# Latent-attention projections in rounded and residual parts, with the residual stream parked in memory meanwhile

## The chip, the cores and the metric

One core of a Trainium2 chip runs the whole program. The metric is the device time of one execution in microseconds; the median of a few runs is compared. A profiled execution gives the trace from which all rows below come, with its own time beside the median.

## What is computed

The reference runs two layers of a decoder over a prompt (1024 tokens and 16 meta tokens) and a sample group (8 sequences of 4 new tokens, each with 2048 cached ones). Layer 0 mixes tokens by multi-head latent attention, layer 1 by RWKV-7; each is followed by a squared-ReLU feed-forward part. The change lies in layer 0:

```python
a = h @ w_qkv_a
c_q = rmsnorm(a[..., :Q_LORA], q_a_norm)
c_kv = rmsnorm(a[..., Q_LORA:Q_LORA + KV_LORA], kv_a_norm)
k_pe = rope(a[..., Q_LORA + KV_LORA:][:, :, None, :], pos)[:, :, 0]
q = (c_q @ w_q_b).reshape(B, T, MLA_HEADS, QK_NOPE + QK_ROPE)
q_pe = rope(q[..., QK_NOPE:], pos)
```

All is f32, with D_MODEL 1024, Q_LORA 384, KV_LORA 256, 8 heads of 128 + 64 query columns and 128 value columns. Prompt and sample tokens stand side by side, T = 1072 tokens, as columns; features lie on the partitions.

## The kernel before

The program is written engine by engine, with semaphores between them and every address in the local memory set by hand. The residual stream `hT` (8 tiles of 128 features by 1072 tokens) stays in local memory throughout layer 0. A large arena holds all else, at hand-made places.

Layer 0 goes through these stages. Tokens are turned into `hT` and normed; TensorE projects them down, in f32, to the query latent `cq` (3 feature tiles), the key and value latent `ckv` (2 tiles) and the raw rotary key. Norms of the latents follow on ScalarE (squares, roots) and VectorE (reciprocals, products). TensorE then turns `ckv` and the rotary key into rows by token, which ScalarE copies into `ctok` for the outputs. All engines meet (`meet`).

The heads come in four pairs. For a pair SP loads four pieces of weights (`load_pair`: `wq`, `wqp` for the rotary queries, `wkv`), all counted by one semaphore. TensorE makes the raw rotary queries of both heads (`raw_queries`), rotates them (`rotated`), and projects queries and keys of one head in three pieces of 384, 384 and 304 tokens (`project`, line 797), all of it in f32 (`product`). ScalarE rounds queries and keys to the rounded form (fp32r) and VectorE subtracts, so that scores are made from high and low parts, five matmuls each. Each head walks through ten query blocks (`for n in range(NQ + 3)`): scores on TensorE, maxima and scaling on VectorE, exponentials on ScalarE, turned probabilities on TensorE, values on TensorE for two blocks at a time. At n = 0, 2 and 3 TensorE also makes value rows (`value_rows`, line 811) from `ckv` and `wkv`. At n = 10, 11 and 12 of a pair's first head the second head is projected; at those of the second head the next pair's raw queries, rotation and first head are.

SP in the meantime gathers the cached pages of the sample group into scratch memory, 32 pages (64 transfers) between two pairs; only after a gather, and once the weights of the pair before are used up, does it load the next pair's weights. After the heads the engines meet again. SP then loads the sample sequences' pages (`load_seq`: four pieces of 640 KB each), three sequences into three buffers at once, then the values' weights `wv`, and each later sequence when a buffer is used up. After the eight sequences the output projection is added to `hT`, quarter of the tokens by quarter (`adds` in `feed`, VectorE).

`round_s` counts the roundings, and GpSimd waits on it by number for the second half of the rotated queries' split. In the tables, line 650 is every ordinary matmul, 658 every turn by TensorE, 2283 ScalarE's `take` (a copy out of a bank), 3031 VectorE's.

Of the kernel before, what the change touches and what calls it, by code (L numbers as in the profile page):

```python
# [57 lines left out]
DVE_HEADS = 44  # L58
# [40 lines left out]

HEADS_AT = {"q_hi": 31328, "q_lo": 31328 + T, "k_hi": 31328 + 2 * T, "k_lo": 31328 + 3 * T, "k2_hi": 37696, "k2_lo": 37696 + T}  # L100
# [116 lines left out]
def program(nc, A, O):  # L217
    ctx = ExitStack()
    with ctx:
# [52 lines left out]
        q2 = [exact(f"q2_{hh}", hh * T, T) for hh in range(2)]  # L272
        with ExitStack() as place:
# [42 lines left out]
        oT = m(KT, T)  # L316
        cq = m(3, T)
        ckv = m(2, T)
        kraw = m(T)
        kfull = m(T)  # L320
        qlat = m(3, DB, H * DS)
        wqp = m(512)[:, 0:384].rearrange("p (k n) -> p k n", k=3)
# [15 lines left out]
        m2 = Carve(m.at)  # L338
        wq = m2(3, 384)
        wkv = m2(2, 512)  # L340
# [215 lines left out]
        wq_s, wq_used, wkv_used = sem("w_q_loaded"), sem("w_q_used"), sem("w_kv_used")  # L556
# [85 lines left out]
        def _(pe):  # L642
# [4 lines left out]
            wq_t, wkv_t, prob_t = Tally(wq_s), Tally(wkv_used), Tally(prob_s)  # L647
# [149 lines left out]
            def project(hh, p, when):  # L797
                at, w = PIECES[p]
                product(rv, lambda j: wq[:, j, hh * 192:hh * 192 + NOPE], lambda j: cq[:, j, at:at + w], 3, w=w)
                product(rv, lambda j: wkv[:, j, hh * 256:hh * 256 + NOPE], lambda j: ckv[:, j, at:at + w], 2, w=w)  # L800
                mark["projected"][when, hh, p] = rv.filled.n

            def two_heads(last):
                when = "last" if last else "loop"
                for hh in range(2):
# [5 lines left out]
                    def value_rows(t0, n):  # L811
                        b = ra.bank()
                        for t in range(n):
                            for k in range(2):
                                ins = mm(b[0:QT, t * VH:(t + 1) * VH], ckv[:, k, (t0 + t) * QT:(t0 + t + 1) * QT],
                                         wkv[:, k, hh * 256 + NOPE:(hh + 1) * 256], k == 0, k == 1)
# [50 lines left out]
                    for n in range(NQ + 3):  # L867
# [23 lines left out]
            raw_queries()  # L891
            rotated(0)
            for p in range(3):
                project(0, p, "first")
            split_t = [Tally(turned_s), Tally(second_s)]
            with pe.Fori(0, H // 2 - 1) as i:
# [5 lines left out]
                wq_t.enter(i, 64)  # L902
# [7 lines left out]
                wq_t.leave(H // 2 - 1)  # L910
# [3131 lines left out]
```

## Time and profile before

| | us |
|---|---|
| median of 3 runs | 3307.57 |
| lowest and highest | 3305.08, 3314.09 |
| profiled execution | 3305.95 |
| its span on the core | 3304.1 |

| Engine | busy us | share of the span |
|---|---|---|
| TensorE matmul | 3176.3 | 96% |
| VectorE | 1840.6 | 56% |
| ScalarE | 1333.0 | 40% |
| GpSimd | 1204.4 | 36% |

The times of rows are microseconds from the span's start. TensorE's matmuls are pipelined, so the step from one start to the next is its pace, not the duration of one; an f32 matmul stands as two records, a rounded one as one. A row of the timeline merges neighbours of one kind (x18), and its bracket gives idle time before it and who ended that.

### The profile page before, as it was taken

The page shows a single profiled execution, that of the slowest core. Times are in us where ns is not written, and L with a number is a line of the kernel's source. Part 1 is how long each engine was busy: PE and PEld are TensorE (multiplying, and loading weights), DVE is VectorE, ACT ScalarE, POOL GpSimd, SP SyncE. Part 2 cuts the span into 40 slices and gives each one's busy share as a digit, 9 for nine tenths or more (in the row PEclk, how much of TensorE's full clock was granted, in tenths as well). Part 3 has the DMA queues.
Part 4 walks back from the last instruction along what each step waited for, and adds up shares of the span by engine and source line. Part 5 has one row for each costly group of instructions (what it writes and reads, how often), then busy time and mean ns, then how long its engine had stood idle before and what let it go on. Part 6 is the DMA issues. An engine that isn't in the chain of part 4 may idle for free.

```text
span 3304.1 us, 69890 instructions
## 1 busy us (share of the span) xinstructions
PE 3176.3 (96%) x25744; PEld 2883.2 (87%) x25744; DVE 1840.6 (56%) x3139; ACT 1333.0 (40%) x2785; POOL 1204.4 (36%) x841
## 2 busy tenths in 40 slices
PE   8999999999999999999999999999999999999998
PEld 6688887687999999997999887877788899999998
DVE  3466663216544478757303377777734644457885
ACT  2244445512444533322213365566521354443332
POOL 0000000010766777731222222223213276677771
PEclk9999999999999999999999999999989999999999
DMA  3122224500444544432213201110152155454442
GB/s 112 43 79 66 69 74 147 179 13 20 151 157 157 184 133 142 133 109 69 90 53 114 99 14 34 33 40 27 31 170 51 46 164 157 157 184 141 140 141 77
DMA packets 306260, 330.39 MB, mean 100 GB/s; under 512 B 54350, under 2 KB 287745, under 8 KB 305954
## 3 DMA queue, kind: packets, MB, share of 16 engines
q1 hardware_dynamic: 300178, 308.64, 29.4%
q0 software_dynamic: 5904, 19.21, 1.8%
q8 instruction: 132, 2.16, 0.3%
q14 instruction: 46, 0.38, 0.0%
HBM read 232.05 MB, written 116.16 MB: 105 GB/s over the span
## 4 chain that ended last, share of the span: by engine, by line
PE 71%; DVE 8%; issue 6%; POOL 5%; PEld 3%; ACT 3%; SPq 2%; DMA 1%; DVEq 0%; POOLq 0%; PEldq 0%; ACTq 0%
PE bank L650 67%; PE bank L658 4%; PEld bank L650 3%; POOL wloA L2066 2%; POOL arena L2066 2%; DVE arena L3579 1%; SPq L1753 1%; DVE hT L3650 1%; POOL wloS L2066 1%; POOL table L2066 1%; SPq L1694 0%; SPq L1748 0%; DVE arena L3039 0%; DVE fb L3284 0%; DVE arena L3596 0%
## 5 line engine op out<-in xcount | busy, mean ns | idle before, releaser
L650 PE MATMUL bank<-arena 128*32 128x128 f32 (+18 forms) x7390 | 949.5, 317 | 37.5 <-DVE hT L3650 12.9
L650 PEld LDWEIGHTS bank<-arena 128*128 128x128 f32 (+9 forms) x7390 | 737.1, 166 | 223.0 <-issue 37.5
L2283 ACT COPY arena<-bank 128x512 f32<-128x512 f32 (+14 forms) x527 | 235.0, 484 | 627.8 <-PE bank L650 427.9
L2066 POOL TENSOR_TENSOR arena<-arena 128x512 f32<-128x512 f32 x120 | 164.9, 1374 | 605.0 <-PE bank L650 376.6
L2506 ACT ACTIVATE whiS<-arena 128x512 fp32r<-128x512 f32 x180 | 112.9, 627 | 406.8 <-POOL arena L2066 391.1
L2066 POOL TENSOR_TENSOR wloA<-arena,whiA 128x512 fp32r<-128x512 f32 x180 | 261.6, 1469 | 13.2 <-ACT whiA L2503 13.2
L2066 POOL TENSOR_TENSOR wloS<-arena,whiS 128x512 fp32r<-128x512 f32 x180 | 239.6, 1345 | 49.1 <-ACT whiS L2506 49.1
L3445 DVE TENSOR_TENSOR hT<-hT,bank 128x536 f32<-128x536 f32 x280 | 197.4, 706 | 80.6 <-PE bank L650 80.1
L658 PE MATMUL bank<-table,arena 128*128 128x128 f32 (+5 forms) x1422 | 181.4, 269 | 29.6 <-DVE arena L3159 13.1
L650 PE MATMUL bank<-hiT,whiS 128*128 128x268 f32 x768 | 199.2, 288 | 6.5 <-DVE loT L3284 3.7
L3289 DVE TENSOR_TENSOR arena<-std,bank 128x268 f32<-128x268 f32 x192 | 80.3, 431 | 219.2 <-PE bank L650 207.6
L658 PEld LDWEIGHTS bank<-table,arena 128*128 128x128 f32 (+5 forms) x1422 | 146.5, 135 | 55.4 <-issue 40.7
L3051 DVE TENSOR_TENSOR hT<-hT,bank 128x268 f32<-128x268 f32 (+2 forms) x112 | 52.2, 472 | 221.6 <-PE bank L650 221.1
L2059 POOL TENSOR_TENSOR q<-arena,q 64x1072 fp32r<-64x1072 f32 x4 | 9.8, 2461 | 440.8 <-ACT q L2371 440.8
L3386 DVE TENSOR_TENSOR arena<-arena 128x268 f32<-128x268 f32 x224 | 139.4, 662 | 41.4 <-ACT arena L2544 39.5
L650 PEld LDWEIGHTS bank<-hiT,whiS 128*128 128x128 f32 x768 | 145.7, 190 | 7.6 <-DVE loT L3284 4.4
L3530 DVE SCALAR_TENSOR_TENSOR x_mix<-arena,prm 128x384 f32<-128x384 f32 (+1 forms) x72 | 45.5, 704 | 169.3 <-PEq L1148 169.0
L2136 POOL TENSOR_TENSOR w_lo<-arena,w_hi 128x2048 fp32r<-128x2048 f32 x12 | 56.8, 4736 | 215.7 <-ACT w_hi L2681 215.7
L650 PE MATMUL bank<-hi,whiA 128*128 128x268 f32 x512 | 132.2, 287 | 3.3 <-DVE fb L3284 3.3
L650 PE MATMUL bank<-loT,whiS 128*128 128x268 f32 x512 | 132.2, 287 | 0.0
L650 PE MATMUL bank<-fb,whiS 128*128 128x268 f32 x512 | 131.8, 287 | 0.0
L650 PE MATMUL bank<-fb,whiA 128*128 128x268 f32 x512 | 131.6, 286 | 0.0
(320 smaller groups left out, 8533.1 us busy)
## 6 DMA issues: line engine op xcount, KB each, us to landing
u_scratch<-arena SPq DMA_DIRECT2D x480, 134.0 KB, 1.9
arena<-in_ffn_w_up SPq DMA_DIRECT2D x64, 512.0 KB, 4.1
arena<-u_scratch SPq DMA_DIRECT2D x56, 536.0 KB, 5.1
arena<-in_ffn_w_down SPq DMA_DIRECT2D x112, 256.0 KB, 4.2
arena<-u_scratch SPq DMA_DIRECT2D x56, 402.0 KB, 5.8
arena<-past_scratch SPq DMA_DIRECT2D x32, 640.0 KB, 7.0
past_scratch<-in_cache_kv_latent SPq DMA_DIRECT2D x128, 128.0 KB, 2.4
past_scratch<-in_cache_k_rope SPq DMA_DIRECT2D x128, 32.0 KB, 2.2
```

What stands on the lines that cost most here:

```text
L650: return pe.matmul(out, lhsT, rhs, start=first, stop=last, skip_group_check=group)
L658: return pe.transpose(out, src, ident[0:rows, 0:rows])
L1753: sp.dma_start(dst, src).then_inc(gather_s, 16)
L2066: return pool.tensor_tensor(out, a, b, op)
L2136: pool.tensor_tensor(w_lo[par][:, :, :], w_raw[par][:, :, :], w_hi[par][:, :, :].bitcast(F32), ALU.subtract).then_inc(wlo_s, 1)
L2283: lane.do(act.copy(dst, b if view is None else view(b)), ring.drained)
L2506: ins = act.activation(hi[name][:, :, :], s2t if name == "S2" else lo32[name], ACT.Copy)
L3051: lane.do(dve.tensor_tensor(hT[:, k, at:at + w], hT[:, k, at:at + w], b[:, 0:w], ALU.add), ring.drained)
L3289: dve.tensor_tensor(out, to, (BV, BA)[s][CHAIN[i]][:, 0:TS], ALU.add).then_inc(to_dve_b[layer].sem, 1)
L3386: dve.tensor_tensor(f.us[q, s], f.us[a, s], f.us[b, s], op).then_inc(diff_b[layer].sem, 1)
L3445: ins = dve.tensor_tensor(to[i], to[i], made, ALU.add)
L3530: ins = dve.scalar_tensor_tensor(out=x_mix[:, k, at:at + w], in0=DX[:, k, at:at + w], scalar=prm[:, k, R_MU + row:R_MU + row + 1], in1=nT[ ...
```

## The change

Latents and weights of the heads' projections are split into a rounded (high) and a remaining (low) part, and each f32 matmul of `raw_queries`, `project` and `value_rows` becomes three rounded ones: high by high, high by low, low by high. The low parts take the places of the f32 values; the high parts need room, and get that of `hT`. So the residual is stored to scratch memory as soon as it is there and loaded back in four quarters between the second and the third sequence's pages. The 32 columns of the new sample tokens, which the sample scores need in f32, are copied aside (`ckv_new`).

On TensorE:

```diff
+            def projection(w_hi, w_lo, x_hi, x_lo, n, w):
+                b = rv.bank()
+                for k in range(n):
+                    mm(b[:, 0:w], w_hi(k), x_hi(k), k == 0, False)
+                    mm(b[:, 0:w], w_hi(k), x_lo(k), False, False)
+                for k in range(n):
+                    ins = mm(b[:, 0:w], w_lo(k), x_hi(k), False, k == n - 1)
+                rv.done(ins)
-            def raw_queries():
-                wq_t.expect(64)
-                pe.wait_ge(wq_s, wq_t.value())
+            def raw_queries(n):
+                lo_t.expect(n)
+                pe.wait_ge(lo_s, lo_t.value())
                 for at, w in PIECES:
-                    product(rv, lambda j: wqp[:, j, :], lambda j: cq[:, j, at:at + w], 3, w=w)
+                    projection(lambda j: wqp_hi[:, j, :], lambda j: wqp_lo[:, j, :],
+                               lambda j: cq_hi[:, j, at:at + w], lambda j: cq_lo[:, j, at:at + w], 3, w)
                             for k in range(2):
-                                ins = mm(b[0:QT, t * VH:(t + 1) * VH], ckv[:, k, (t0 + t) * QT:(t0 + t + 1) * QT],
-                                         wkv[:, k, hh * 256 + NOPE:(hh + 1) * 256], k == 0, k == 1)
+                                mm(out, ckv_hi[:, k, rows], wkv_hi[:, k, v], k == 0, False)
+                                mm(out, ckv_hi[:, k, rows], wkv_lo[:, k, v], False, False)
+                            for k in range(2):
+                                ins = mm(out, ckv_lo[:, k, rows], wkv_hi[:, k, v], False, k == 1)
-            raw_queries()
+            raw_queries(4)
             rotated(0)
+            lo_t.expect(5)
+            pe.wait_ge(lo_s, lo_t.value())
```

`project` changes in the same way. On SP:

```diff
+            sp.wait_ge(a_drained, 10)
+            sp.wait_ge(v_drained, 10)
+            sp.dma_start(h_d[:, :], hx[:, :]).then_inc(early_put, 16)
...
             load_seq(0, range(3, 4))
             load_seq(1)
+            sp.wait_ge(early_put, 16)
+            for q in range(4):
+                load_hidden(q)
             load_seq(2)
```

On ScalarE, ahead of its copies into `ctok`, behind the meeting, and in the second head of a pair:

```diff
+            act.wait_ge(early_put, 16)
+            act.wait_ge(wq_s, wq_t.value())
+            rounded(wqp_hi, wqp)
+            for p, (at, w) in enumerate(PIECES):
+                act.wait_ge(norm_s, 7 + p)
+                rounded(cq_hi[:, :, at:at + w], cq[:, :, at:at + w])
             for t in range(NQ + 1):
...
             meet(act, here)
+            rounded(wkv_hi, wkv)
+            for at, w in PIECES:
+                rounded(ckv_hi[:, :, at:at + w], ckv[:, :, at:at + w])
+            rounded(wq_hi, wq)
...
+                        if hh == 1 and not last and n == 7:
+                            wq_t.expect(64)
+                            act.wait_ge(wq_s, wq_t.value())
+                            rounded(wqp_hi, wqp)
+                        if hh == 1 and not last and n == 8:
+                            rounded(wq_hi, wq)
+                        if hh == 1 and not last and n == 9:
+                            rounded(wkv_hi, wkv)
```

In a step of the second head these stand behind the copies of turned probabilities of step n - 2 and ahead of the exponentials of step n. On VectorE:

```diff
+            rounded()
+            rest(wqp_lo[:, :, :], wqp, wqp_hi)
+            for at, w in PIECES:
+                rounded()
+                rest(cq_lo[:, :, at:at + w], cq[:, :, at:at + w], cq_hi[:, :, at:at + w])
             meet(dve, here)
...
+                        if hh == 1 and not last and n == 7:
+                            rounded()
+                            rest(wqp_lo[:, :, :], wqp, wqp_hi)
+                        if hh == 1 and not last and n == 8:
+                            rounded()
+                            rest(wq_lo[:, :, :], wq, wq_hi)
+                        if hh == 1 and not last and n == 9:
+                            split_w_kv()
...
             take_raw_queries()
+            split_w_kv()
+            for at, w in PIECES:
+                rounded()
+                rest(ckv_lo[:, :, at:at + w], ckv[:, :, at:at + w], ckv_hi[:, :, at:at + w])
+            rounded()
+            rest(wq_lo[:, :, :], wq, wq_hi)
             rotated(0)
```

Here `rounded` waits for ScalarE's next rounding and `rest` subtracts; `split_w_kv` does so in four instructions. In a step they stand behind the maxima of step n and the scaling of step n - 1. In `adds`, VectorE waits for the quarter of the residual that it adds to. GpSimd's waits by number on `round_s` and the count of VectorE's ordered operations change with the new ones.

## Rows read from the trace of the kernel before

**Rows 1.** Busy time by stage, columns PE, PEld, DVE, ACT, POOL, clock, DMA share, GB/s.
```profile
161.00:505.00 344.00, 329.85 (x2119) 287.12 (x2120) 223.84 (x567) 149.14 (x367) 7.39 (x3) 1.00 0.25 72
...
30.00:35.00 5.00, 5.00 (x18) 3.08 (x18) 4.96 (x8) 2.17 (x2) 0.00 (x0) 1.00 0.01 3
```

**Rows 2.** Timeline (start, us, engine, line, operation), f32 products and value rows.
```profile
58.63 0.56 DVE L3031 COPY arena<-bank 128x384 f32<-128x384 f32 x1 [4.60 <-PE bank L650]
...
63.79 0.56 DVE L3031 COPY arena<-bank 128x384 f32<-128x384 f32 x1 [4.60 <-PE bank L650]
...
163.32 1.91 PE L650 MATMUL bank<-arena 128*104 128x128 f32 x16
...
164.99 0.43 PE L650 MATMUL bank<-k_hi,q_hi 128*104 128x416 f32 x1
```

**Rows 3.** Timeline of TensorE, rounded matmuls of 384 and of 104 columns.
```profile
1546.02 0.34 PE L650 MATMUL bank<-x_hi,w_lo 128*128 128x384 f32 x1
1546.20 0.34 PE L650 MATMUL bank<-x_hi,w_hi 128*128 128x384 f32 x1
...
167.10 0.25 PE L650 MATMUL bank<-k_hi,q_lo 128*104 128x104 f32 x1
167.19 0.25 PE L650 MATMUL bank<-k_hi,q 128*104 128x104 f32 x1
```

**Rows 4.** Timeline, the stage ahead of the heads.
```profile
135.69 5.83 ACT L2283 COPY arena<-bank 104x320 f32<-104x320 f32 x11
...
140.62 1.43 DVE L3039 SCALAR_TENSOR_TENSOR arena<-arena,prm,std 128x304 f32<-128x304 f32 x3
...
142.30 5.64 PE L650 MATMUL bank<-arena 128*128 128x384 f32 x18 [1.24 <-DVEq L630]
...
148.49 1.27 DVE L3075 TENSOR_TENSOR arena<-arena 128x1072 f32<-128x1072 f32 x1
...
160.86 0.43 PE L650 MATMUL bank<-k_hi,q_hi 128*104 128x416 f32 x1 [1.05 <-DVE k_lo L3123]
```

**Rows 5.** Timeline of ScalarE, one pass over 1152 columns.
```profile
118.10 1.16 ACT L2308 ACTIVATE arena<-arena 128x1152 f32<-128x1152 f32 x1
```

**Rows 6.** Timeline, the second pair: its first scores, its end, the next pair's scores.
```profile
260.82 0.43 PE L650 MATMUL bank<-k_hi,q_hi 128*104 128x416 f32 x1
...
332.30 0.83 ACT L2283 COPY arena<-bank 104x416 f32<-104x416 f32 x2 [0.44 <-PE bank L658]
...
336.93 0.42 ACT L2283 COPY arena<-bank 104x312 f32<-104x312 f32 x1 [2.88 <-PE bank L658]
...
337.87 0.59 DVE L3144 COPY arena<-bank 104x416 f32<-104x416 f32 x1 [0.72 <-PE bank L650]
...
338.46 6.85 PE L650 MATMUL bank<-arena 128*128 128x384 f32 x26
...
339.69 0.55 DVE L3159 TENSOR_SCALAR arena<-arena 104x624 f32<-104x624 f32 x1
...
359.09 0.43 PE L650 MATMUL bank<-k_hi,q_hi 128*104 128x416 f32 x1
```

**Rows 7.** Timeline, the second pair's weights: the load's issue, TensorE's wait.
```profile
233.37 1.49 SPq L1694 DMA_DIRECT2D arena<-in_mla_w_q_b  x3
...
240.12 6.92 PE L650 MATMUL bank<-arena 128*128 128x384 f32 x26 [1.50 <-DMA arena<-in_mla_w_kv_b]
```

**Rows 8.** Third sequence: transfers 545 to 549; landing (issue 544.2, us last); first use.
```profile
DMA packets 1186, 1.48 MB, mean 369 GB/s; under 512 B 33, under 2 KB 1186, under 8 KB 1186
...
arena<-past_scratch SPq DMA_DIRECT2D x1, 640.0 KB, 11.5
...
565.57 1.51 PE L658 MATMUL bank<-table,arena 128*128 128x128 f32 x12
```

**Rows 9.** A gap on TensorE, and the stage behind it (columns as rows 1).
```profile
1519.49 6.70 PE L650 MATMUL bank<-arena 128*128 128x304 f32 x18 [3.59 <-DVE arena L3039]
...
1519.70:1523.10 3.40, 3.40 (x8) 2.22 (x8) 3.40 (x3) 0.00 (x0) 0.00 (x0) 0.50 0.00 0
```

More of the change, by code:

```diff
@@ L97 @@
     at["dn_hi"] = [at["w"][2 * n] for n in (2, 3, 4, 5)]
+LATENTS_AT = {"cq": 17152, "ckv": 20368, "wqp": 25424, "wq": 28080, "wkv": 29232}
 HEADS_AT = {"q_hi": 31328, "q_lo": 31328 + T, "k_hi": 31328 + 2 * T, "k_lo": 31328 + 3 * T, "k2_hi": 37696, "k2_lo": 37696 + T}
@@ L272, in program @@
         q2 = [exact(f"q2_{hh}", hh * T, T) for hh in range(2)]
+        cq_lo, ckv_lo = exact("cq_lo", LATENTS_AT["cq"], 3, T), exact("ckv_lo", LATENTS_AT["ckv"], 2, T)
+        wqp_lo, wq_lo, wkv_lo = [exact(f"{name}_lo", LATENTS_AT[name], *dims)
+                                 for name, *dims in (("wqp", 3, P), ("wq", 3, 384), ("wkv", 2, 512))]
+        cq_hi, ckv_hi = x_hi[:, 0:3, :], x_hi[:, 3:5, :]
+        xf, at = x_hi[:, :, :].rearrange("p k t -> p (k t)"), 5 * T
+        wq_hi, at = xf[:, at:at + 3 * 384].rearrange("p (k n) -> p k n", k=3), at + 3 * 384
+        wqp_hi, at = xf[:, at:at + 3 * P].rearrange("p (k n) -> p k n", k=3), at + 3 * P
+        wkv_hi, at = xf[:, at:at + 2 * 512].rearrange("p (k n) -> p k n", k=2), at + 2 * 512
+        wkn_lo, at = xf[:, at:at + 4 * NOPE].rearrange("p (k h n) -> p k h n", k=2, h=2), at + 4 * NOPE
+        assert at <= KT * T
         with ExitStack() as place:
@@ L316, in program @@
         oT = m(KT, T)
+        assert m.at == LATENTS_AT["cq"]
         cq = m(3, T)
+        assert m.at == LATENTS_AT["ckv"]
         ckv = m(2, T)
@@ L321, in program @@
         qlat = m(3, DB, H * DS)
+        assert m.at == LATENTS_AT["wqp"]
+        ckv_new = Carve(m.at + 3 * P)(2, ND)
         wqp = m(512)[:, 0:384].rearrange("p (k n) -> p k n", k=3)
@@ L338, in program @@
         m2 = Carve(m.at)
+        assert m2.at == LATENTS_AT["wq"]
         wq = m2(3, 384)
+        assert m2.at == LATENTS_AT["wkv"]
         wkv = m2(2, 512)
@@ L909, in _ @@
                 prob_t.leave(H // 2 - 1)
-                wq_t.leave(H // 2 - 1)
+                lo_t.leave(H // 2 - 1)
                 wkv_t.leave(H // 2 - 1)
@@ L3096, in _, with rest, rounded @@
             norm(ckv, ckv, 2, R_KVN, mark["norm_kv"])
+            lane.settle()
+            lane.do(dve.tensor_copy(ckv_new, ckv[:, :, NP:T]))
+            round_t, lo_t = Tally(round_s), Tally(lo_s)
+            def rest(out, raw, hi):
+                return lane.do(dve.tensor_tensor(out, raw, hi.bitcast(F32), ALU.subtract), lo_t)
+            def rounded():
+                round_t.expect()
+                dve.wait_ge(round_s, round_t.value())
             for p in range(3):
                 norm_piece(cq, cq, 3, R_QN, Tally(a_drained, mark["norm_q"][p]), *PIECES[p])
+            rounded()
[3 more added lines that the diff above has]
+                rest(cq_lo[:, :, at:at + w], cq[:, :, at:at + w], cq_hi[:, :, at:at + w])
             meet(dve, here)
@@ L3113, in rotated, with split_w_kv @@
                                             qpe[half, NP:T].rearrange("p (b q) -> p b q", q=DS)))
-            round_t = Tally(round_s)
+            def split_w_kv():
+                rounded()
+                value = [t.rearrange("p k (h a n) -> p k h a n", h=2, a=2)[:, :, :, 1, :] for t in (wkv_lo[:, :, :], wkv, wkv_hi)]
+                nope = [t.rearrange("p k (h a n) -> p k h a n", h=2, a=2)[:, :, :, 0, :] for t in (wkv, wkv_hi)]
+                for k in range(2):
+                    lane.do(dve.tensor_tensor(value[0][:, k], value[1][:, k], value[2][:, k].bitcast(F32), ALU.subtract))
+                    ins = dve.tensor_tensor(wkn_lo[:, k], nope[0][:, k], nope[1][:, k].bitcast(F32), ALU.subtract)
+                    lane.do(ins, lo_t if k == 1 else None)
             def split_projected(p):
@@ L3204, in _ @@
                 round_t.leave(H // 2 - 1)
+                lo_t.leave(H // 2 - 1)
             two_heads(H // 2 - 1, True)
@@ L3254, in adds @@
                     s, l = QUARTERS[q]
+                    if layer == 0 and ks[0] == 0:
+                        dve.wait_ge(hidden_back[q][0], hidden_back[q][1] + 16)
                     for k in ks:
```

38 lines of the change are left out of this document (28 added, 10 removed).

## The prediction, made before the change was run

> **What bounds the kernel now.** I read the stage table first, by windows. The heads of the latent attention begin at 161 us, and from there to 505 us TensorE is busy 330 of 344 us, VectorE 224 and ScalarE 149 [rows 1]: TensorE sets the pace and the other two have room, but only as long as TensorE waits for nothing of theirs. The stage ahead of it, from 135 to 161 us, is a chain through all engines [rows 4]. The reader then looks at three places, each in the order of time: the stage ahead of the heads, the end of a pair of heads, and the page loads of the sample group. All sums are made against the profiled execution, 3305.95 us; the median of the runs shown is 3307.57, 1.6 us more, which is inside their spread (3305.08 to 3314.09).
>
> **TensorE's own work.** An f32 product of eight k-steps over 384 tokens comes every 5.16 us (copies at 58.63 and 63.79), so one k-step takes 0.645 us [rows 2]; over 304 tokens by columns 0.51. Rounded operands go at 0.176 us a matmul for 384 columns (1546.02 to 1546.20) [rows 3], by columns 0.139 for 304. Three of them stand for one f32 step: 0.528 against 0.645 and 0.417 against 0.51. Over the three pieces a k-step saves 2 x 0.117 + 0.093 = 0.33 us. A pair of heads has 3 k-steps of raw queries and 2 x 5 of projections, 13 in all: 4.3 us a pair, 17 us for four pairs.
>
> The value rows go the other way. Now 8 k-steps of 128 columns (16 records from 163.32, next operation at 164.99) take 1.67 us, 0.209 each [rows 2]. The nearest row for a short rounded matmul on 104 stationary columns is the 104-column score: 0.09 us apart (167.10 to 167.19) [rows 3], though its 104 columns at the 384-column pace would take 0.048. So short ones pay a floor, and three cost 0.27: 0.06 more per k-step, 20 k-steps a head, 1.2 us a head. Bounds: at the pace of columns alone (3 x 0.06) it gains 0.6 us a head, at the floor it loses 1.2. I take 0.9, since TensorE already waits about half a microsecond early in each head and swallows some: +7 us over eight heads.
>
> The Trainium skill (TensorE: Matmul & The Clock Gate, Back-to-back issue gap) says that in a stream of weight loads and matmuls both set the spacing, with about 81 ns at 128 columns. By that, as an estimate, three would cost 0.24 and the eight heads 5 us instead of 7 to 10; the score row, at 91 ns, agrees in kind and stands higher.
>
> **The stage ahead of the heads.** The store of the residual (128 x 8576 x 4 bytes, 4.39 MB) can be issued once the last tile is copied, near 30 us. From there the transfer engines stand idle (share 0.01, 3 GB/s) [rows 1], and ScalarE waits for the store only after 135 us, so it costs nothing. Without that cover it would cost its own length, about 12 us at the pace of [rows 8].
>
> ScalarE now starts the eleven copies of token latents at 135.69 and ends them at 141.52 [rows 4]. It will first wait for the first pair's weights, round `wqp`, and round `cq` piece by piece, the last after the norm that ends at 142.05 (140.62 + 1.43) [rows 4]. 912 columns take about 0.95 us by the 1.16 us of 1152 [rows 5]: 143.0. Four of the copied banks lie ready by then, the other seven follow at the 0.53 us of now, less what is left of the four: done near 148. The meeting of the engines, now at the norm's end, 142.1, moves to 148.1: **+6 us**. SP meets too, so its page gather begins 6 us later.
>
> After the meeting the raw queries take 5.64 - 3 x 0.33 = 4.65 us (142.30) [rows 4]: 152.9; copies and the cosine product on VectorE end at 154.7 (before: 148.49 + 1.27 = 149.8). There VectorE, in order, gets the splits of `wkv` (four of 256 columns, 0.36 each), `ckv` (768, 768 and 608 columns, 0.92, 0.92, 0.74) and `wq` (1152, 1.37), scaled from 1.27 us for 1072 columns (148.49) [rows 4]: 5.4 us, to 160.2. ScalarE's roundings are ahead of it. Behind them on VectorE stands the rotation; TensorE's projections wait for the splits too. From the end of the cosine product to the first scores it took 149.8 to 160.86 [rows 4], bound by VectorE's and ScalarE's rounding and splitting of queries and keys, and that stays. So the first scores come at 160.86 + 4.9 + 5.4 = 171.2: **+10.4 us** for the stage. Bounds: 6 if the splits hide under the waits of that chain, 12 if all eleven copies go at 0.53 and the chain behind the splits is no shorter for the projections.
>
> **A pair of heads.** At its end VectorE and ScalarE get the next pair's weights to round and split in steps 7, 8 and 9 of the second head, and the raw queries of TensorE wait for all three. Taken from the second pair [rows 6], where the weights have landed in time: ScalarE copies step 5's turned probabilities until 333.13 (332.30 + 0.83), then rounds `wqp` (0.5). VectorE splits it (0.5), which delays its step 8 by about as much. ScalarE gets step 6's turned probabilities only at 336.93, for 0.42, then rounds `wq` (1.16) until 338.5. VectorE waits for that, splits it (1.37) until 339.9, takes an output (0.4), does the maxima of step 9 and the scaling of step 8, which now last from 337.87 to 340.24 (339.69 + 0.55), 2.4 us, and splits `wkv` (4 x 0.36): **344.2**. TensorE is ready for the raw queries at 338.46 [rows 6]: 5.8 us idle. From there to the next pair's scores it took 20.6 us (359.09) [rows 6]; raw queries and first projections save 8 x 0.33 = 2.6, of which VectorE's chain leaves about 2.1: 18.5. So the end of a pair takes 5.8 - 2.1 = **+3.7 us** more. Bounds: +1.5 if the waits of VectorE absorb more, +5.
>
> Inside the pair the second head's projections (5 k-steps) gain 1.65 us and the value rows lose 2 x 0.9: +0.15.
>
> In the first pair the weights bind. The load is issued at 233.37, when the gather of 32 page pairs ends, and TensorE already waits for it until 240.12 [rows 7]. The gather starts 6 us later: landed at 246.1. ScalarE will be at its gate at 171.2 + 72.3 + 0.15 = 243.7 (333.13 lies 72.3 after that pair's first scores, 260.82 [rows 6]) and stalls 2.4 us. The wait for step 6's probabilities then vanishes in it, so that the raw queries start about 0.5 us later than without the stall; as the old wait of 1.5 us is gone, the first pair costs 3.7 + 0.15 + 0.5 - 1.5 = +2.9 in all. Later pairs are longer than their gather and don't wait.
>
> To the end of the heads: 10.4 + 2.9 + 2 x 3.85 + 0.15 (the last pair has no next) = **+21.1 us**.
>
> **The clock.** After a 3.59 us gap on TensorE the granted clock fell to half for 3.4 us (1519.7 to 1523.1, 0.50) [rows 9]. Three gaps of about four to six microseconds are new, and work behind them is bound by TensorE: 3 x 1.7 = **+5 us**; bounds 0, and 10 if the low stretches are twice as long. The gap ahead of the heads costs nothing more, as VectorE is late there.
>
> The Trainium skill (TensorE: Matmul & The Clock Gate, Why this matters for your kernels) says to leave no idle gaps between bursts of matmuls, because the gate falls back. That rule speaks against this change; [rows 9] agree with it. Without any fall the sum would be 5 us less.
>
> **The residual's way back.** Four loads of 1.1 MB go ahead of the third sequence's pages on SP's queue. At 369 GB/s [rows 8] 4.39 MB take 11.9 us. The third sequence's first pages are issued at 544.2 and land 11.5 us later, at 555.7; TensorE turns them at 565.57 [rows 8], 9.9 us later. With 2.0 us for these and a little more for the pieces behind them, which stand closer to their use, TensorE waits about **+2.4 us** (0 if 1072-byte rows go faster, 6 if they go a third slower). Behind them on SP stand `wv` and the fourth sequence, which is asked for only when the first is used up and has one more sequence of time. The additions of the residual come after all sequences, so their new wait is free.
>
> **Sum:** 21.1 + 5 + 2.4 = 28.5 us on 3305.95: 3334 us, 0.86% slower.
>
> **Rivals.**
> 1. *The splits stay hidden.* VectorE is busy only two thirds of the heads; if its waits absorb the new work, the pair ends cost -0.6 each instead of +3.7 and no clock falls. Then 10.4 - 1.8 + 0.6 + 2.4 = +11.6: 3317 us. For it: idle shares [rows 1]. Against: steps 7 to 9 are in series between two engines.
> 2. *Deeper stalls.* Low clock twice as long (+5), pages late by 6 instead of 2.4 (+3.6), pair ends at +5 (+3.9): 28.5 + 12.5 = +41, 3347 us. Against: only one gap of that size stands in [rows 9], and its low stretch was the short one.
> 3. *Faster.* Short rounded matmuls go by their columns (-5 us), the projections' gain remains whole (17 us, of which 2.6 lies in the stage ahead), and the splits hide in both places. 6 - 14.5 - 5 + 2.4 = -11: 3295 us. It decides for faster only if the waits for splits fall under 10 us in all. The score row at 0.09 us speaks against it.
> 4. *Nothing much changes*: TensorE's gain of 17 us pays for late splits at the pair ends and the value rows are nearly free, so that the stage ahead is repaid: within 10 us, 3308 us. It needs pair ends at -2.
>
> **How the numbers follow.** A measurement here can tell about 0.3% (10 us). Forecast 0.52, rival 1 0.18, rival 2 0.14, rival 3 0.05, rival 4 0.11. Faster 0.05; same 0.13 (rival 4, a little of rival 1); slower 0.82. The likeliest is 3334, its own range 3324 to 3345; for 8 in 10 it must reach rival 1 and part of rival 2: 3316 to 3349.
>
> **What would show it.** In the profile after: the first scores near 171 us instead of 160.9; a gap of some 4 to 6 us on TensorE ahead of each pair's raw queries, released by VectorE, with a half clock behind it; rounded value-row matmuls 0.09 us apart; pairs some 2 to 4 us longer; a wait for pages near the third sequence of 1 to 3 us. It is wrong if TensorE runs on without a gap at the pair ends, or if short rounded matmuls come 0.06 us apart.

## The result, and the profile after

The changed kernel takes 3338.18 us (median; 3336.06 to 3340.45) beside 3306.32 of the kernel before: 1.0094 times as long, 95% interval 1.0075 to 1.0113. The forecast was 3334, the range 3316 to 3349. Its profiled execution took 3336.52 us with a span of 3334.7, 30.6 more than before. All stages are compared between the two profiled executions. The stages behind the sample group, which the change touches only by one wait of VectorE, take between 2648.6 and 2658.4 us in the traces of all kernels here, so a stage time says more than a whole time about differences of a few microseconds.

| stage, us | before | after | measured | predicted |
|---|---|---|---|---|
| first scores of the first pair | 160.86 | 173.66 | +12.8 | +10.4 |
| first pair, to the next one's first scores | 99.96 | 104.69 | +4.7 | +4.6 (2.9, clock 1.7) |
| second pair | 98.26 | 102.75 | +4.5 | +5.55 (3.85, clock 1.7) |
| third pair | 98.27 | 102.45 | +4.2 | +5.55 |
| fourth pair, to its last exponential | 78.14 | 77.88 | -0.3 | +0.15 |
| sample stage | 115.08 | 119.18 | +4.1 | +2.4 |
| rest | | | +0.6 | 0 |

The sample stage is counted from that exponential to a wait of TensorE of 1.17 us behind the eight sequences, the same in all traces. A k-step is one slice of 128 features of a product.

The page of after, busy time (part 1) and granted clock in 40 slices (part 2):

```profile
PE 3181.0 (95%) x26060; PEld 2920.2 (88%) x26060; DVE 1860.1 (56%) x3170; ACT 1346.2 (40%) x2803; POOL 1202.6 (36%) x841
...
PEclk9999999989999999999999999999989999999999
```

TensorE is busy 4.7 us longer, in a span 30.6 us longer: 25.9 us of the loss are idle time of TensorE, and its busy time holds the stretches at half clock. The rest of this section shows where.

The stage ahead of the heads, timeline of after (the counterpart of [rows 4]):

```profile
137.91 2.63 ACT L2404 ACTIVATE x_hi<-arena 128x384 fp32r<-128x384 f32 x3 [2.75 <-DMA arena<-in_mla_w_kv_b]
...
142.79 6.07 PE L676 MATMUL bank<-table,arena 128*104 128x128 f32 x21 [6.11 <-ACT arena L2332]
...
144.64 0.43 ACT L2332 COPY arena<-bank 104x320 f32<-104x320 f32 x1 [0.45 <-PE bank L676]
...
145.51 0.42 ACT L2332 COPY arena<-bank 104x320 f32<-104x320 f32 x1 [0.45 <-PE bank L676]
...
149.39 0.69 PE L668 MATMUL bank<-x_hi 128*128 128x384 f32 x1 [0.54 <-ACTq L648]
...
156.45 1.28 DVE L3149 TENSOR_TENSOR arena<-arena 128x1072 f32<-128x1072 f32 x1
...
161.55 1.35 DVE L3176 TENSOR_TENSOR wq_lo<-arena,x_hi 128x1152 fp32r<-128x1152 f32 x1
...
162.95 0.44 PE L668 MATMUL bank<-x_hi 128*128 128x384 f32 x1 [4.42 <-DVE wq_lo L3176]
...
173.66 0.43 PE L668 MATMUL bank<-k_hi,q_hi 128*104 128x416 f32 x1 [1.35 <-DVE k_lo L3220]
```

Windows of after, ahead of the heads and at the end of the second pair (columns as [rows 1]; the clock is the third number from the end):

```profile
139.83:153.48 13.65, 10.16 (x34) 6.75 (x35) 6.14 (x9) 9.68 (x18) 0.00 (x0) 0.50 0.11 27
...
355.87:361.08 5.21, 0.00 (x0) 0.00 (x1) 5.07 (x14) 2.75 (x6) 0.00 (x0) 0.73 0.25 69
361.08:365.11 4.03, 4.03 (x13) 4.03 (x14) 1.03 (x2) 0.00 (x0) 0.00 (x0) 0.50 0.23 68
```

ScalarE waits 2.75 us for weights and rounds; meanwhile nobody empties TensorE's banks, and TensorE idles 6.11 us in the midst of its turns. From 139.83, still inside this gap, its granted clock is half (1.2 GHz) for 13.65 us: the copies follow 0.87 us apart instead of 0.53, and the raw queries, at 149.39 instead of 142.30, begin at the low clock.

The end of the second pair, timeline of after (the counterpart of [rows 6]):

```profile
354.49 1.18 ACT L2404 ACTIVATE x_hi<-arena 128x1152 fp32r<-128x1152 f32 x1
...
355.32 0.55 PE L676 MATMUL bank<-table,arena 104*104 104x104 f32 x4
...
355.69 1.36 DVE L3176 TENSOR_TENSOR wq_lo<-arena,x_hi 128x1152 fp32r<-128x1152 f32 x1 [1.72 <-ACT x_hi L2404]
...
360.53 0.42 DVE L3211 TENSOR_TENSOR x_hi<-arena,x_hi 128x256 fp32r<-128x256 f32 x1
...
361.08 0.68 PE L668 MATMUL bank<-x_hi 128*128 128x384 f32 x1 [5.21 <-DVE x_hi L3211]
...
367.41 1.42 PE L668 MATMUL bank<-arena 104*128 104x208 f32 x8
```

The chain of the prediction stands there link by link, and TensorE waits 5.21 us for its last one, the split of `wkv`. The raw queries take 6.33 us (361.08 to 367.41), the first 4.03 of them at half clock.

Value rows of after (eight k-steps; the counterpart of the value rows of [rows 2]), then the third sequence, SP's queue and first use (the counterpart of [rows 8]):

```profile
176.10 0.23 PE L668 MATMUL bank<-x_hi 128*104 128x128 f32 x1
176.16 0.25 PE L668 MATMUL bank<-wkv_lo,x_hi 128*104 128x128 f32 x1
176.25 0.26 PE L668 MATMUL bank<-x_hi 128*104 128x128 f32 x1
...
178.27 0.38 PE L668 MATMUL bank<-k_hi,q_hi 128*104 128x416 f32 x1
```

```profile
570.33 12.91 SPq L1818 DMA_DIRECT2D hT<-hidden_scratch  x4
583.27 7.61 SPq L1730 DMA_DIRECT2D arena<-past_scratch  x4
```

```profile
594.25 2.82 PE L676 MATMUL bank<-table,arena 128*128 128x128 f32 x12 [2.60 <-DMA arena<-past_scratch]
```

24 short rounded matmuls take 2.17 us, 0.090 each, where 8 k-steps in f32 took 1.67. The four loads of the residual hold SP's queue for 12.9 us, the third sequence's pages come 2.60 us late, and its first turns take 2.82 us instead of 1.51.

### The profile page after: what moved, and what is told of

Its sections match the earlier page's. It is cut to its first block, busy times and chain, and to the rows that moved or that the text cites. A ratio compares the mean times of both kernels' runs of the same rounds, so it can differ in the third digit from the quotient of the medians.

```text
span 3334.7 us, 70593 instructions
## 1 busy us (share of the span) xinstructions
PE 3181.0 (95%) x26060; PEld 2920.2 (88%) x26060; DVE 1860.1 (56%) x3170; ACT 1346.2 (40%) x2803; POOL 1202.6 (36%) x841
## 4 chain that ended last, share of the span: by engine, by line
PE 59%; DVE 7%; PEld 6%; POOL 3%; issue 3%; ACT 2%; DMA 1%; SPq 1%; DVEq 0%; PEldq 0%; ACTq 0%; POOLq 0%
PE bank L668 57%; PEld bank L668 6%; PE bank L676 2%; DVE arena L3694 1%; POOL wloA L2115 1%; DVE hT L3765 1%; POOL arena L2115 1%; POOL wloS L2115 1%; DVE arena L3711 0%; SPq L1818 0%; DVE arena L3113 0%; DVE fb L3399 0%; DMA arena<-past_scratch 0%; ACT arena L2854 0%; DVEq L3899 0%
## 5 line engine op out<-in xcount | busy, mean ns | idle before, releaser
L668 PE MATMUL bank<-arena 128*128 128x268 f32 (+16 forms) x6758 | 814.7, 312 | 34.5 <-DVE hT L3765 13.6
L668 PEld LDWEIGHTS bank<-arena 128*128 128x128 f32 (+7 forms) x6758 | 642.9, 164 | 187.0 <-issue 35.3
```

What stands on the lines that cost most here:

```text
L668: return pe.matmul(out, lhsT, rhs, start=first, stop=last, skip_group_check=group)
```

## The experiments

The theory going in (W): TensorE's waits for splits, and the low clock behind them, carry the loss, and the residual's way back adds a little. Rivals: the short rounded matmuls carry it (F), or the residual's transfers (D).

**The residual alone,** in the kernel before: the store, the loads and the waits of `adds`.

```diff
+            sp.dma_start(h_d[:, :], hT[:, :, :].rearrange("p k t -> p (k t)")).then_inc(early_put, 16)
...
             load_seq(1)
+            sp.wait_ge(early_put, 16)
+            for q in range(4):
+                load_hidden(q)
             load_seq(2)
```

> The kernel before (3306 us) with the residual stored early and loaded back in four quarters ahead of the third sequence's pages, and nothing else of the change: hT stays where it is, so the same values come back. Theory W (waits for the splits of weights, and the half clock behind them, carry the loss; the residual adds a little): +2.5 to +4 us, 3309 to 3310, with a wait of TensorE of 2 to 3 us for pages at the third sequence and a half clock of some 3.4 us behind it. Rival D (the residual's transfers carry the loss): +15 us or more, or also a wait elsewhere. Rival F (short rounded matmuls carry the loss) agrees with W here.

Measured: 3311.17 us, 1.0016 of before (1.0007 to 1.0026). The sample stage takes 119.25 us, +4.2. Timeline of that kernel, the third sequence:

```profile
566.72 1.93 PE L659 MATMUL bank<-table,arena 128*128 128x128 f32 x12 [2.40 <-DMA arena<-past_scratch]
568.43 0.43 PE L651 MATMUL bank<-arena,table 128*128 128x4 f32 x2
568.72 2.67 PE L659 MATMUL bank<-table,arena 128*128 128x128 f32 x12
```

The wait is 2.40 us; the slow turns behind it are the other 1.8. Rival D falls. Two other differences of this run offset each other. The raw queries ran at half clock for 3.41 us and took 7.34 us instead of 5.64, behind a wait of 1.24 us that stands in the kernel before too [rows 4], where the granted clock then is 1.00 from 142.30 to 148.00:

```profile
140.85 7.34 PE L651 MATMUL bank<-arena 128*128 128x384 f32 x18 [1.24 <-DVEq L631]
```

```profile
141.04:144.45 3.41, 3.41 (x6) 1.79 (x6) 0.00 (x0) 0.00 (x0) 0.00 (x0) 0.50 0.35 91
```

And the first pair takes 98.26 us instead of 99.96: the engines met at 140.67 instead of 142.13, so the gather ended sooner and no wait for weights is left.

**The residual later.**

```diff
-            sp.wait_ge(early_put, 16)
-            for q in range(4):
-                load_hidden(q)
             load_seq(2)
             for k in range(2):
                 load(wv[:, k, :, :], ...
+            sp.wait_ge(early_put, 16)
+            for q in range(4):
+                load_hidden(q)
             for n in range(3, DB):
```

> The changed kernel (3338 us) with the four loads of the residual moved behind the third sequence's pages and the values' weights. Theory W: the wait of 2.60 us for pages goes and the half clock behind it (3.4 us, worth 1.3 us in the turns) too: -2.5 to -4 us, 3334 to 3335.5; the fourth sequence still lands in time. Rival D: -15 us or more. If only the place of the wait moves, to the fourth sequence: 0.

Measured: 3334.22 us, 1.0086 (1.0064 to 1.0107). The sample stage takes 115.09 us, as before (115.08), and the turns of the third sequence start without a wait (load_last's timeline):

```profile
591.58 1.51 PE L676 MATMUL bank<-table,arena 128*128 128x128 f32 x12
```

So the residual's way back costs 4.1 us in its place and nothing behind the third sequence.

**Separate waits for the splits.**

```diff
-                                raw_queries(3)
+                                raw_queries(1)
...
                                 rotated(1)
+                                lo_t.expect(2)
+                                pe.wait_ge(lo_s, lo_t.value())
                                 project(0, 0, when)
```

> The changed kernel (3338 us), but TensorE's raw queries at the end of a pair wait only for the split of the rotary weights, and a second wait, for the splits of the other two, stands ahead of the next pair's first projection. Theory W: the gaps of 4.61, 5.21 and 5.21 us ahead of the raw queries go, since the rotary weights are split 4.5 us before TensorE asks, and with them the three half clock stretches of 6.83 us: -5 to -6.5 us a pair, -15 to -20 in all, 3318 to 3323. Rival F (short rounded matmuls carry the loss, and VectorE's late splits only show in another place): the gap moves to the rotation or to the first projection, -3 us or less in all.

Measured: 3317.8 us, 1.0046 (1.003 to 1.0062), where the changed kernel has 1.0094. Timeline, the same place in the second pair, and its window:

```profile
347.08 0.55 PE L676 MATMUL bank<-table,arena 104*104 104x104 f32 x4
347.40 0.42 PE L668 MATMUL bank<-x_hi 128*128 128x384 f32 x1
...
354.75 2.06 PE L668 MATMUL bank<-arena,table 128*128 128x384 f32 x6 [0.71 <-DVE arena L3107]
```

```profile
346.00:365.00 19.00, 18.22 (x112) 16.54 (x111) 14.57 (x28) 9.93 (x19) 2.51 (x1) 1.00 0.23 62
```

VectorE does the same splits in the same order; only TensorE's wait is nearer to its use. The gap and the half clock are gone, a wait of 0.71 us is left, and the pairs take 97.38, 97.20 and 96.97 us: 18.3 us less than the changed kernel's in all, and *less* than before (99.96, 98.26, 98.27). Rival F is not the larger part.

**The clock alone:** TensorE works through the gap.

```diff
                             if n == NQ:
+                                b = rv.bank()
+                                for j in range(26):
+                                    mm(b[:, 0:384], cq_hi[:, 0, 0:P], cq_lo[:, 0, 0:384], True, True)
                                 raw_queries(3)
```

> The changed kernel (3338 us), but ahead of the wait for the splits at a pair's end TensorE makes 26 rounded matmuls of 384 columns from parts of the query latent, into the bank that the raw queries then write over: 26 x 0.176 = 4.6 us of work that nobody reads. The wait stays as long as it is. Theory W (the half clock behind the gap costs by itself): the stretches of 6.83 us at half clock behind the three gaps go, the raw queries take some 4.7 us instead of 6.3, and a pair is 1.5 to 2 us shorter: -4.5 to -6 us in all, 3332 to 3334. Rival V (VectorE's chain behind the splits sets the time, and TensorE's slow clock hides beside it): 0, within 1 us, though the clock is full.

Measured: 3330.65 us, 1.0077 (1.0062 to 1.0091). Timeline, second pair, and window:

```profile
353.39 4.77 PE L668 MATMUL bank<-cq_lo,x_hi 128*128 128x384 f32 x26
358.75 0.44 PE L668 MATMUL bank<-x_hi 128*128 128x384 f32 x1 [0.59 <-DVE x_hi L3214]
...
363.25 1.42 PE L668 MATMUL bank<-arena 104*128 104x208 f32 x8
```

```profile
353.00:364.00 11.00, 10.41 (x65) 10.09 (x65) 7.35 (x18) 3.39 (x7) 0.00 (x0) 1.00 0.24 69
```

The wait for the split is about as long as in the changed kernel (353.39 to 358.75), but the raw queries take 4.50 us instead of 6.33, and the pairs are 2.82, 1.88 and 1.69 us shorter. That is the price of the clock: 1.8 us a gap where the weights lie ready, as the prediction had it (in the first pair it is more, and why was not tested). Filler that nobody reads gains 6.4 us over the three pairs. The Trainium skill (TensorE: Matmul & The Clock Gate, Why this matters for your kernels) asks for bursts of matmuls without longer idle gaps between them; by that rule, the trace agrees: the same wait costs less when TensorE works through it.

**Value rows in f32, with the gaps and without.** In the changed kernel, then in the one with separate waits:

```diff
                             for k in range(2):
-                                mm(out, ckv_hi[:, k, rows], wkv_hi[:, k, v], k == 0, False)
-                                mm(out, ckv_hi[:, k, rows], wkv_lo[:, k, v], False, False)
-                            for k in range(2):
-                                ins = mm(out, ckv_lo[:, k, rows], wkv_hi[:, k, v], False, k == 1)
+                                ins = mm(out, ckv_hi[:, k, rows].bitcast(F32), wkv_hi[:, k, v].bitcast(F32), k == 0, k == 1)
```

> The changed kernel (3338 us) with the value rows as one f32 matmul per k-step on the high parts alone; the two products with low parts are left out of them. Rival F: value rows now cost 24 matmuls at 0.090 us, 2.17 us for eight k-steps, against 1.67 in f32, 1.25 us a head: -8 to -10 us, 3328 to 3330. Theory W agrees with F on the size but holds that it leaves two thirds of the loss in place: the gaps at the pair ends stay at 4.6 to 5.2 us. If TensorE's waits inside a head swallow the difference: 0 to -4.

> The kernel with separate waits (3318 us), and value rows as one f32 matmul per k-step on the high parts alone, the two products with low parts left out, as in the earlier run with gaps. There a pair became 0.24 to 0.44 us shorter and the way from the first to the second head 0.68. If the gaps had hidden the price of the short rounded matmuls: now 1.25 us a head, pairs 2 to 2.5 us shorter, -8 to -10 us in all, 3308 to 3310. If waits inside a head hide it: as before, pairs 0.5 to 1 us shorter, -2 to -4 us.

Measured: 3334.84 us, 1.0087 (1.0065 to 1.011), and 3315.36 us, 1.0029 (1.0019 to 1.0039). The first lies 3.3 us under the changed kernel, as expected if waits inside a head swallow the difference. On TensorE the eight k-steps go back to 1.66 us (timeline of the first):

```profile
175.34 1.91 PE L668 MATMUL bank<-x_hi 128*104 128x128 f32 x16
177.00 0.43 PE L668 MATMUL bank<-k_hi,q_hi 128*104 128x416 f32 x1
```

Without gaps the first pair falls by 0.40, the second and third by 1.45 and 1.39 us, and from the first scores to the last exponential it is 4.6 us, some 0.6 to 0.7 a head. By its later pairs the second run lies between its two expectations: TensorE spends 1.25 us more a head (20 k-steps at 0.0625), and a wait of 0.52 to 0.54 us that each head of before had ahead of a turn (ending at 270.28 and 315.55 in the second pair) swallows the rest; it is gone in the kernel with separate waits and back in this run. With the gaps the second pair falls by only 0.43, though its first half alone falls by 0.67. The window shows why: behind the same gap of 5.21 us the low clock lay over 6.15 us of work instead of 4.03, which takes back 1.06.

```profile
357.23:364.05 6.82, 6.15 (x19) 6.15 (x20) 1.66 (x5) 0.00 (x0) 0.00 (x0) 0.50 0.26 72
```

**Projections in f32,** in the kernel with separate waits:

```diff
                 for k in range(n):
-                    mm(b[:, 0:w], w_hi(k), x_hi(k), k == 0, False)
-                    mm(b[:, 0:w], w_hi(k), x_lo(k), False, False)
-                for k in range(n):
-                    ins = mm(b[:, 0:w], w_lo(k), x_hi(k), False, k == n - 1)
+                    ins = mm(b[:, 0:w], w_hi(k).bitcast(F32), x_hi(k).bitcast(F32), k == 0, k == n - 1)
```

> The kernel with separate waits (3318 us), with each projection as one f32 matmul per k-step on the high parts alone; the products with low parts are left out, the splits stay. By the step of the prediction that three rounded matmuls save 0.33 us per k-step: 13 k-steps, 4.3 us a pair if TensorE alone binds, 1.65 us on the way from the first to the second head (44.18 now, 45.8 then), 15 to 17 us in all, 3333 to 3335. If ScalarE's and VectorE's rounding and splitting of queries and keys bind beside them: 1 to 2.5 us a pair, 4 to 10 in all, 3322 to 3328.

Measured: 3332.46 us, 1.0097 (1.0082 to 1.0113). The first half of the second pair takes 45.99 us instead of 44.34, +1.65, just the predicted size; the whole pair 99.84 instead of 97.20, +2.64. The run's +14.7 us by the medians look like the first expectation, but 4.4 of them lie ahead of the first scores (177.01 against 172.65), where the second low stretch lasts 6.83 us instead of 3.41; the pairs grow by only 2.6 to 3.0 each. So the eight k-steps at the end of the second pair are worth 1.0 us there (1.3 at the third's), not 2.6. With the value rows' +1.45 the balance is -1.65 - 1.0 + 1.45 = -1.2 us a pair; measured against before it is -1.06.

Where the other 1.6 us are, the kernel with the filled gap shows. From the raw queries to the next first scores it does the same matmuls as the one with separate waits. Windows of this stretch, filled gap first (columns as [rows 1]):

```profile
358.75:376.93 18.18, 18.18 (x111) 17.32 (x112) 11.86 (x20) 5.98 (x13) 2.52 (x1) 1.00 0.23 67
```

```profile
347.40:367.23 19.83, 19.00 (x115) 17.16 (x113) 16.54 (x32) 9.10 (x20) 2.51 (x1) 1.00 0.24 66
```

With the splits done ahead, the stretch takes 18.18 us, 2.45 less than the 20.63 of before (338.46 to 359.09 [rows 6]): almost the whole gain. With separate waits the splits, and the pair's last maxima and scaling, lie beside it, VectorE is busy 16.54 us of it instead of 11.86, and it takes 1.65 us longer. Of these 0.86 lie ahead of the rotation, where TensorE waits 0.71 us for VectorE's copies of the raw queries, 0.60 between the rotation and the scores, and 0.19 in the raw queries.

**The stage ahead of the heads.** First the copies between the roundings (`take_latents(a, b)` makes the copies a to b - 1; the loop of all eleven behind the roundings goes):

```diff
+            take_latents(0, 5)
             act.wait_ge(early_put, 16)
             act.wait_ge(wq_s, wq_t.value())
             rounded(wqp_hi, wqp)
             for p, (at, w) in enumerate(PIECES):
                 act.wait_ge(norm_s, 7 + p)
                 rounded(cq_hi[:, :, at:at + w], cq[:, :, at:at + w])
+                if p == 0:
+                    take_latents(5, 8)
+            take_latents(8, NQ + 1)
```

> The changed kernel (3338 us), but ScalarE copies five token latents ahead of its wait for the weights, three between the first and the second rounding of the query latent, and the last three behind the third. Theory W: TensorE's gap of 6.11 us at 136.67 shrinks below 2 us, the meeting of the engines moves from 149.3 to some 145.3, the 13.65 us at half clock behind the gap go in whole or in part, and the first exponentials of the heads start 4 to 6 us sooner (179.1 now): -4 to -6 us, 3332 to 3334. Rival V (VectorE's nine splits behind the meeting set the start): the start moves by as much as the meeting, 4 us, and no more, whatever the clock.

Measured: 3330.34 us, 1.0074 (1.006 to 1.0089). Raw queries and window of that kernel:

```profile
144.60 0.69 PE L668 MATMUL bank<-x_hi 128*128 128x384 f32 x1 [4.92 <-DVEq L648]
```

```profile
141.27:148.10 6.83, 3.50 (x11) 3.50 (x12) 3.37 (x4) 4.66 (x9) 0.00 (x0) 0.50 0.16 41
```

The heads start at 168.62, 5.0 us sooner. The gap inside the turns is gone, but in place of the gap of less than 2 us that was expected there is one of 4.92 behind the turns, since the engines meet only after VectorE's splits of `cq`; the low clock is 6.83 us long instead of 13.65.

Then the splits behind the meeting, done while TensorE makes the raw queries:

```diff
-            take_raw_queries()
             split_w_kv()
...
             rest(wq_lo[:, :, :], wq, wq_hi)
+            take_raw_queries()
             rotated(0)
```

> The changed kernel (3338 us), but ahead of the first pair VectorE does its eight splits of weights and latents before it copies the raw queries instead of behind them; it waits for TensorE there, 7.30 us. Theory W (the splits in series with the raw queries cost the start their length): the 4.42 us gap ahead of the first projections shrinks below 3 us and the first exponential starts 3 to 4 us sooner: -3 to -4 us, 3334 to 3335. Rival A (ScalarE's roundings behind the meeting, 4.2 us, or TensorE's half clock bind there): -1 us or less.

Measured: 3334.43 us, 1.0087 (1.0066 to 1.0107). TensorE's 4.42 us gap becomes 1.87 and the first scores come at 168.59 (timeline of that kernel):

```profile
156.46 2.07 PE L668 MATMUL bank<-arena,table 128*128 128x384 f32 x6 [1.87 <-DVE arena L3105]
...
158.14 0.57 PE L668 MATMUL bank<-x_hi 128*128 128x384 f32 x1
...
168.59 0.53 PE L668 MATMUL bank<-k_hi,q_hi 128*104 128x416 f32 x1 [2.01 <-DVE k_lo L3220]
```

But a wait of 2.01 us then stands ahead of these, with a half clock behind it from 168.77 to 172.19, and the first half of the pair takes 46.12 us instead of 44.54. The pair's second half grows by 1.4 as well: SP asks for the second pair's weights at 239.63, hardly sooner than the 240.59 of the changed kernel, because the gather starts with the meeting. Of 5.1 us at the start 1.9 are left at the heads' end (559.54 against 561.42).

**The mends together.** Separate waits, the residual later and the copies between the roundings:

> The changed kernel with all three: separate waits for the splits, the residual loaded behind the third sequence, the copies of the token latents between the roundings. If the three are independent, -20 -2.5 -4.5 = -27 us: 3311, still 5 to 7 us above the kernel before (3304.7), which leaves the splits ahead of the first pair as the rest of the loss. If it beats the kernel before, the loss at the start was worth more than the 4.5 us.

Measured: 3312.98 us, 1.0025 (1.0015 to 1.0036). First scores at 170.88, pairs 97.46, 97.17 and 96.95, sample stage 115.12. Up to the first scores this is the program of the run with the copies between (168.62); the 2.3 us between the two go with 17.1 us of half clock there instead of 10.2. With the splits first as well:

> Separate waits, residual behind the third sequence, copies between the roundings, and the splits ahead of the copies of the raw queries: the kernel with three of them measured 3313 us. Theory W: 3 to 4 us less, 3309 to 3310, level with the kernel before (3305) within 0.2%. It beats it only if the start comes back to 166 us.

Measured: 3311.36 us, 1.0017 (1.0007 to 1.0026); first scores at 164.90, but the first pair takes 101.19 us, of which 46.11 its first half: the low clock and the late weights, as above. The last version is meant to mend both: the engines meet ahead of the splits of `cq`, and the first gather is shorter.

```diff
+            meet(dve, here)
             rounded()
             rest(wqp_lo[:, :, :], wqp, wqp_hi)
             for at, w in PIECES:
                 rounded()
                 rest(cq_lo[:, :, at:at + w], cq[:, :, at:at + w], cq_hi[:, :, at:at + w])
-            meet(dve, here)
...
-                gather((i - 1) * 32, 32)
+                gather((0, 27, 59)[i - 1], (27, 32, 32)[i - 1])
...
-            gather(96, 32)
+            gather(91, 37)
```

ScalarE meets ahead of the third piece's rounding, and TensorE's raw queries wait for `cq_lo` piece by piece.

> The kernel with four mends (3311 us), and two more: the engines meet ahead of the splits of the query latent and TensorE waits for them piece by piece, so that the meeting comes at some 141 us instead of 145; and the first gather takes 27 pages instead of 32, the last 37, so that the second pair's weights are asked for some 13 us earlier. Theory W: the heads start 3 us sooner (171.9 then), the first pair falls from 99.65 to some 97.4 us; in all -4 to -5.5 us, 3306 to 3307, level with the kernel before (3305.9). It beats the kernel before only if the heads' end, 538.1 with four mends, comes to 530 or earlier (535.5 there).

Measured: 3302.32 us, 0.9998 (0.9989 to 1.0007): level with the kernel before. Its span of 3301.0 us is 33.7 shorter than the changed kernel's. Timeline of TensorE, raw queries and first scores:

```profile
144.74 0.66 PE L668 MATMUL bank<-x_hi 128*128 128x384 f32 x1 [2.97 <-DVE cq_lo L3188]
...
165.33 0.43 PE L668 MATMUL bank<-k_hi,q_hi 128*104 128x416 f32 x1 [2.00 <-DVE k_lo L3232]
```

The meeting comes at 142.53 instead of 145.07 with four mends, but the first scores do not come sooner (165.33 against 164.90; 3 us were expected): TensorE now waits 2.97 us for the splits of `cq`, with a half clock behind it, and 2.38 ahead of the rotation. The first pair falls from 101.19 to 97.36. Against the kernel before the first scores are 4.5 us later, the pairs -2.6, -1.1 and -1.3, the fourth -0.3, the sample stage +0.04: the heads end 0.84 us sooner than before. The -2.6 holds the 1.5 us that the first pair of before waits for weights, which is the gather's doing and not the projections'. So rounded projections pay, by about 1.1 us a pair, and the stage that prepares them takes it back. No version here beats the kernel before.

## Why the prediction was right or wrong

The forecast of +28.5 us stands beside a measured +30.6 in the profiled execution (+31.9 by the medians). The mechanisms that it adds up are in the trace; one gap was missing from it, and several terms were mis-sized. That the sum came so close is in part luck: the start was priced 2.4 us too low and the sample stage 1.7, the four pairs together 2.7 too high.

- **TensorE's own work.** Projections: right in a pair's first half (1.65 us predicted and measured), and at its end in the changed kernel, where 18.5 us from the raw queries to the scores stand beside 18.18 at full clock (the filled gap). The 1.0 us of the run with f32 projections holds for separate waits only. Value rows: the pace is the predicted 0.09 us, 0.0625 more per k-step. The Trainium skill (TensorE: Matmul & The Clock Gate, Back-to-back issue gap) has about 81 ns at 128 columns; the trace has 90, and the trace decides. The price taken, 0.9 us a head, is 0.6 to 0.7 without gaps.
- **The stage ahead of the heads.** Mis-sized: +12.8 instead of +10.4, above its upper bound of 12. The step that failed is "the other seven follow at the 0.53 us of now": ScalarE's wait and roundings were in the sum, but not that TensorE's turns stand still meanwhile. Behind that gap of 6.11 us the turns and the raw queries ran at half clock, and the copies came 0.87 us apart. The meeting came at +7.1 instead of +6, and the raw queries with their copies and the cosine product took 8.3 us (149.39 to 157.73) where the sum had 6.6 (148.1 to 154.7). The splits behind took 5.1 us (157.76 to 162.90), 5.4 predicted. "The gap ahead of the heads costs nothing more, as VectorE is late there" held for the gap that it meant, the second one, of 4.42 us: in the run with the splits first, without the low clock behind it, the projections begin 4.8 us sooner (158.14) and the first scores 5.1, 0.3 more.
- **The pair's end.** The chain over steps 7 to 9 and its releaser were right, 5.2 us for 5.8. The second pair grew by 4.5 instead of 5.55: the gap is 0.6 shorter, the work ahead of it came to -0.1 instead of +0.15 (first scores to raw queries 82.73 less the gap of 5.21, against 77.64), and from there to the next scores it took 20.02 against 20.63, -0.6 instead of -0.4 (-2.1 and the clock's 1.7). In the first pair ScalarE's stall for weights was 3.29 us (2.4 predicted), and the pair came out within 0.2.
- **The clock.** Right for the three gaps: 1.8 us each (1.7 predicted) by the run that fills them, though a stretch is 6.83 us long and not 3.4, since some of it lies over the gap itself. Missing were the stretches ahead of the heads and behind the late pages.
- **The residual's way back.** The wait is 2.60 us (2.4 predicted), but it brings its own half clock: 4.1 us in all.
- **Rivals.** Rival 1, hidden splits at 3317, is not what the kernel does, but one moved wait gives 3318: the room on VectorE was there, the order of TensorE's wait kept it from use. Rival 2 had the length of the low stretches right and their price wrong. Rival 3 fell: without the gaps at the pair ends and with the residual in a free place the kernel is level, not faster. Rival 4 needed pair ends at -2 us; the first three pairs grew by 4.2 to 4.7. By the sum's own 5.55 they were to grow more than the "2 to 4 us" that the prediction names as a sign.

Open is how the 1.65 us that a pair's end takes longer beside the other engines' work divide between the splits and the rest, and between VectorE and ScalarE.

## What to carry to other kernels

When operands are prepared by other engines, let each wait of TensorE cover only what its next matmuls read: the same splits made the first three pairs 18 us longer in all behind one wait than behind two. Even where no gap is left, work that other engines do beside a stretch can hold it back: 1.65 us a pair end here. Price a gap on TensorE as its length plus half of the low-clock stretch that lies over work behind it (4.03 us of it cost 1.8 here), and look for such gaps in the preparing stage too, where an engine that stops emptying banks makes them. A stage that starts sooner gains only if the transfers that its successors need start sooner as well.

## What the runs showed of the hardware

- The low clock behind the same wait does not always cost the same: behind gaps of 5.21 us it lay over 4.03 us of work in one kernel and 6.15 in another.
- Gaps of one to three microseconds can be followed by half clock or not: 2.60 and 2.40 us for pages and 2.01 ahead of the first scores were followed by half clock, while in the last version gaps of 2.38 us (ahead of the rotation, at 153.20) and 2.00 (ahead of the first scores) were not. A gap of 1.24 us ahead of the same raw queries was followed by it with the residual alone and not in the kernel before.
- 24 short rounded matmuls cost TensorE 0.5 us more than the 16 records of eight f32 k-steps, yet the kernel only about half of that.
